# The second layer's recurrent unit, gates, norm and rotation done between the units of its input product

**Trace summary.** How to read it: one execution, slowest core, us unless ns; L and a number is a source line. 1 busy time by engine, 2 the same in 40 slices (tenths; PEclk the granted TensorE clock), 3 DMA queues, 4 the chain that set the end, 5 groups by cost and what they waited for, 6 DMA issues and landing times.

```text
span 3670.3 us, 63061 instructions
## 1 busy us (share of the span) xinstructions
PE 3272.1 (89%) x23462; PEld 3054.3 (83%) x23462; DVE 1828.0 (50%) x2932; ACT 1365.5 (37%) x1923; POOL 55.5 (2%) x102
## 2 busy tenths in 40 slices
PE   8999986897899999999999825569878999999998
PEld 7999973796699999999999813349767999999998
DVE  4444642454465655565654345435445545454453
ACT  4344750344343333333343233224434333333332
POOL 0000000000000000000000001000000000000000
PEclk9999998997799999999999958869977999999999
DMA  5444439642355555464544302065324444444442
GB/s 208 149 139 146 143 124 331 240 150 82 120 178 186 180 175 192 165 206 165 185 157 161 134 18 99 26 205 182 126 82 149 161 160 160 162 160 166 161 163 106
DMA packets 100099, 568.99 MB, mean 155 GB/s; under 512 B 12098, under 2 KB 13250, under 8 KB 46002
## 3 DMA queue, kind: packets, MB, share of 16 engines
q1 hardware_dynamic: 87842, 521.07, 41.3%
q0 software_dynamic: 8720, 37.94, 3.1%
q10 hardware_dynamic: 3456, 8.91, 0.7%
HBM read 552.10 MB, written 15.76 MB: 155 GB/s over the span
## 4 chain that ended last, share of the span: by engine, by line
PE 85%; DVE 4%; ACT 4%; DMA 3%; issue 2%; SPq 1%; DVEq 0%; ACTq 0%; POOL 0%; POOLq 0%
PE ps L566 25%; PE ps L567 24%; PE ps L573 24%; DMA ring<-in_dil_v 1%; PE ps L1366 1%; PE ps L1379 1%; PE ps L767 1%; PE ps L489 1%; DMA ring<-in_dil_k 1%; PE ps L1138 1%; ACT arena L1601 0%; PE ps L1254 0%; PE ps L1237 0%; PE ps L1767 0%; PE ps L977 0%
## 5 line engine op out<-in xcount | busy, mean ns | idle before, releaser
L566 PE MATMUL ps<-x_hi,w_hi 128*128 128x288 f32 (+1 forms) x4560 | 1259.1, 301 | 32.0 <-DVE x_lo L528 20.3
L567 PE MATMUL ps<-x_lo,w_hi 128*128 128x288 f32 (+1 forms) x4560 | 1245.4, 299 | 0.0
L541 ACT ACTIVATE w_hi<-ring 128x1024 fp32r<-128x1024 f32 (+1 forms) x842 | 858.2, 1039 | 958.6 <-PE ps L573 949.0
L549 DVE TENSOR_TENSOR w_lo<-ring,w_hi 128x1024 fp32r<-128x1024 f32 (+1 forms) x842 | 975.3, 1199 | 49.4 <-ACT w_hi L541 49.4
L566 PEld LDWEIGHTS ps<-x_hi,w_hi 128*128 128x128 f32 x4560 | 873.5, 192 | 46.2 <-issue 24.7
L567 PEld LDWEIGHTS ps<-x_lo,w_hi 128*128 128x128 f32 x4560 | 876.9, 192 | 1.8
L573 PE MATMUL ps<-x_hi,w_lo 128*128 128x288 f32 (+1 forms) x4560 | 709.0, 298 | 0.0
L573 PEld LDWEIGHTS ps<-x_hi,w_lo 128*128 128x128 f32 x4560 | 649.4, 190 | 0.0
L566 PE MATMUL ps<-hid_hi,w_hi 128*128 128x288 f32 x2048 | 557.3, 297 | 16.0 <-DVE hid_lo L702 16.0
L567 PE MATMUL ps<-hid_lo,w_hi 128*128 128x288 f32 x2048 | 555.2, 297 | 0.0
L566 PEld LDWEIGHTS ps<-hid_hi,w_hi 128*128 128x128 f32 x2048 | 386.6, 189 | 17.8 <-issue 17.8
(11 more groups left out here) (371 smaller groups left out, 2259.2 us busy)
## 6 DMA issues: line engine op xcount, KB each, us to landing
ring<-in_mlp SPq DMA_DIRECT2D x256, 1024.0 KB, 4.8
ring<-in_ev_w_in SPq DMA_DIRECT2D x56, 1024.0 KB, 5.1
ring<-in_od_w_in SPq DMA_DIRECT2D x37, 1024.0 KB, 4.8
ring<-in_w_out SPq DMA_DIRECT2D x32, 1024.0 KB, 4.9
ring<-in_dil_k SPq DMA_DIRECT2D x32, 640.0 KB, 5.7
ring<-in_dil_v SPq DMA_DIRECT2D x32, 640.0 KB, 6.0
ring<-in_mem_w_kv SPq DMA_DIRECT2D x16, 1024.0 KB, 4.8
cmp_pages<-in_cmp POOLq DMA_DIRECT2D x64, 256.0 KB, 2.9
```

The source lines that it names most:

```text
L541: act.activation(WH[:, (w.chunk + c) % CHUNKS, 0:cw], slot(w.seg, j)[:, half * CH:half * CH + cw], ACT.Copy).then_inc(w_hi, 1)
L549: dve.tensor_tensor(WL[:, (w.chunk + c) % CHUNKS, 0:cw], slot(w.seg, j)[:, half * CH:half * CH + cw], WH[:, (w.chunk + c) % CHUNKS, 0:cw]. ...
L566: pe.matmul(bank, h, hi[:, half * kc + k, 0:cols], start=(half == 0 and k == 0), stop=False)
L567: pe.matmul(bank, h, lo[:, half * kc + k, 0:cols], start=False, stop=False)
```

**Starting point.**

| what | value |
|---|---|
| median of 3 runs | 3670.06 us (3666.41 to 3671.2) |
| the profiled execution, its span | 3671.91 us, 3670.3 us |
| PE, DVE, ACT busy over the span | 89%, 50%, 37% |
| granted clock over the span | 0.927 |
| PE / DVE / ACT busy, clock in 2100 to 2150 us | 9.94 / 21.65 / 9.06 us of 50, 0.54 |
| the same in 2150 to 2208 us | 9.74 / 25.52 / 21.57 us of 58, 0.50 |
| the same in 2208 to 2247 us | 20.73 / 25.09 / 16.73 us of 39, 0.85 |
| the same in 2257 to 2330 us | 48.65 / 35.92 / 24.73 us of 73, 0.83 |

**Computes.**

```python
p = rmsnorm(x) @ od_w_in              # q, k_cmp, v_cmp, k_slc, v_slc, k_win, v_win, gates, lx, ly
q, k = rope(rmsnorm(q) * g), ...      # 8 query heads, 2 x 3 key heads: 14 tiles of 128 channels
gates = sigmoid(gates)                # 3 per head
c = conv4(lx) + b                     # 4 taps in time, 8 blocks of 128 channels
r, i = sigmoid(c @ w_a + b_a), sigmoid(c @ w_i + b_i)     # block-diagonal, 8 blocks
a = exp(-8 * softplus(-lam) * r)
h[t] = a * h[t-1] + sqrt(1 - a * a) * i * c
out = concat(attention(q, k, v, gates), h * gelu(ly)) @ od_w_out
```

**Patch.** The product's units come in another order: the gates' tile first, then the 8 of `lx`, the 8 of `ly`, then queries, keys and values. The weights in memory are laid out in that order. Each engine's loop over units is written out, and carries pieces of the later work in its slots: the recurrent blocks in slots 2 to 17, its whole-row steps in 18 to 29, and the norm and rotation of one tile in each of slots 24 to 36, of two in the last. The 14 tiles' rates are taken one by one (`Ln`, then `Exp`, for each), before it was all `Ln` and one `Exp`. The block weights are read where GpSimd's queue loads them and no longer copied. The stores of `lx` and `lru_h` and the two table loads behind them still wait for the end of the product.

```diff
--- before.py
+++ after.py
+OD_ORDER = [GT] + list(range(LX, LX + 8)) + list(range(LY, LY + 8)) + list(range(LX))
 ...
-            s.lru_seg = ring.segment(1)
-            s.lru = stage("lru", H)
-            s.prep = [(stage("prep", H), NQ, G_OD), (stage("prep", G), KCM, G_OD + H), (stage("prep", G), KSL, G_OD + 10),
-                      (stage("prep", G), KWN, G_OD + 12)]
+            s.prep = []
 ...
+        l_w, l_xin, l_xc = (bigf[:, 10 * T + a_:10 * T + b_] for a_, b_ in ((0, 2048), (2048, 2051 + LW), (2051 + LW, 2051 + 2 * LW)))
+        l_a = bigf[:, 11 * T:11 * T + H * LW].rearrange("p (h t) -> p h t", h=H)
+        htf = HT[:, :, :].rearrange("p k t -> p (k t)")
+        l_inv, l_par, l_sp, l_s = (htf[:, a_:b_] for a_, b_ in ((0, 2496), (2496, 2816), (2816, 2880), (2880, 2888)))
+        QTILES = list(range(NQ, NQ + H)) + [KCM, KCM + 1, KSL, KSL + 1, KWN, KWN + 1]
+        QRUN = [0] * H + [1, 1, 2, 2, 3, 3]
+        QGAIN = [G_OD + i for i in range(14)]
+        MIXED = 2 * H
+        QSLOT = list(range(24, 37)) + [36]
 ...
+        def odd_act(act, w):
+            def squares(p):
+                act.wait_ge(tile_free, w.tile + 4 + OD_ORDER.index(QTILES[p]) + 1)
+                act.activation(q_sq[p % 2], BIG[:, QTILES[p], :], ACT.Square).then_inc(sem("mix_sq"), 1)
+
+            def rates(p):
+                act.wait_ge(sem("mix_sum"), MIXED + p + 1)
+                if p > 1:
+                    act.wait_ge(sem("mix_prep"), MIXED + p - 1)
+                act.activation(q_rs[p % 2], PS[:, 6 + p % 2, 0:T], ACT.Ln, scale=1.0 / HD, bias=EPSC).then_inc(sem("mix_ln"), 1)
+                act.wait_ge(sem("mix_ln"), MIXED + p + 1)
+                act.activation(q_rs[p % 2], q_rs[p % 2], ACT.Exp, scale=-0.5).then_inc(sem("mix_rstd"), 1)
+            for u in range(w.n):
+                if u + w.ahead < w.n:
+                    weights_act(act, w, u + w.ahead, 0)
 ...
+                if u >= 3 and u % 2 == 1 and u < 3 + 2 * H:
+                    h = (u - 3) // 2
+                    act.wait_ge(sem("lru_mm"), h + 1)
+                    act.activation(l_r[:, h, :], PS[:, 4, 0:LW], ACT.Sigmoid, bias=l_par[:, L_BA + h:L_BA + h + 1])
+                    act.activation(l_i[:, h, :], PS[:, 5, 0:LW], ACT.Sigmoid, bias=l_par[:, L_BI + h:L_BI + h + 1]).then_inc(sem("lru_sig"), 1)
+                if u == 18:
+                    act.wait_ge(sem("lru_la"), 1 + H)
+                    act.activation(l_a[:, :, :], l_r[:, :, :], ACT.Exp).then_inc(sem("lru_exp"), 1)
 ...
+                if u == 22:
+                    act.wait_ge(tile_free, w.tile + 4 + OD_ORDER.index(LY + H - 1) + 1)
+                    ly = BIG[:, LY:LY + H, :]
+                    act.activation(ly, ly, ACT.Gelu_apprx_tanh).then_inc(sem("lru_gelu"), 1)
+                if u == 23:
+                    act.wait_ge(sem("lru_b2"), 1)
+                    act.activation(l_r[:, :, :], l_r[:, :, :], ACT.Sqrt).then_inc(sem("lru_sqrt"), 1)
+                if u == 23:
+                    squares(0)
+                for p in range(14):
+                    if QSLOT[p] == u:
+                        rates(p)
+                        if p + 1 < 14:
+                            squares(p + 1)
 ...
+        def odd_pe(pe, w, groups):
+            for u in range(w.n):
+                unit_pe(pe, w, u, 0, XH, XL, T, groups)
+                if u == 1:
+                    pe.wait_ge(tile_free, w.tile + 5)
+                    for i, w_ in ((0, P), (1, P), (2, NS)):
+                        mm = pe.matmul(PS[0:w_, 6, i * 24:(i + 1) * 24], BIG[0:24, GT, i * P:i * P + w_], IDENT[0:24, 0:24], start=True, stop=True)
+                    mm.then_inc(sem("gate_rows"), 1)
+                if u >= 3 and u % 2 == 1 and u < 3 + 2 * H:
+                    h = (u - 3) // 2
+                    pe.wait_ge(sem("lru_xc"), h + 1)
+                    if h:
+                        pe.wait_ge(sem("lru_sig"), h)
+                    pe.matmul(PS[:, 4, 0:LW], l_w[:, h * P:(h + 1) * P], l_xc, start=True, stop=True)
+                    pe.matmul(PS[:, 5, 0:LW], l_w[:, (H + h) * P:(H + h + 1) * P], l_xc, start=True, stop=True).then_inc(sem("lru_mm"), 1)
+                for p in range(14):
+                    if QSLOT[p] == u:
+                        if p == 0:
+                            pe.wait_ge(sem("mix_rotation"), 2)
+                            pe.wait_ge(sem("lru_sig"), H)
+                            pe.wait_ge(sem("gate_exp"), 1)
+                        if p > 1:
+                            pe.wait_ge(sem("mix_prep"), MIXED + p - 1)
+                        pe.wait_ge(sem("mix_sq"), MIXED + p + 1)
+                        pe.matmul(PS[:, 4 + p % 2, 0:T], q_rot[QRUN[p]], BIG[:, QTILES[p], :], start=True, stop=True).then_inc(sem("mix_rot"), 1)
+                        pe.matmul(PS[:, 6 + p % 2, 0:T], ONES, q_sq[p % 2], start=True, stop=True).then_inc(sem("mix_sum"), 1)
+        def odd_dve(dve, chain, w, st):
 ...
+            def prepared(p):
+                tile = BIG[:, QTILES[p], :]
+                dve.wait_ge(sem("mix_rot"), MIXED + p + 1)
+                dve.tensor_tensor(q_t2, PS[:, 4 + p % 2, 0:T], SIND[:, 0:T], ALU.mult)
+                chain(dve.scalar_tensor_tensor(out=q_t1, in0=tile, scalar=GAIN[:, QGAIN[p]:QGAIN[p] + 1], in1=COSD[:, 0:T], op0=ALU.mult, op1=ALU.mult))
+                chain(dve.tensor_tensor(tile, q_t1, q_t2, ALU.add))
+                dve.wait_ge(sem("mix_rstd"), MIXED + p + 1)
+                dve.tensor_tensor(tile, tile, q_rs[p % 2], ALU.mult).then_inc(sem("mix_prep"), 1)
 ...
+            for u in range(w.n):
+                dve.wait_ge(w_used, multiplied(w, u, 0))
+                if u == 28:
+                    dve.wait_ge(sem("lru_scan"), 2)
+                dve.tensor_tensor(BIG[:, OD_ORDER[u], :], PS[:, (w.tile + u) % 4, 0:T], RMS[:, 0:T], ALU.mult).then_inc(tile_free, 1)
+                if u + w.ahead < w.n:
+                    weights_dve(dve, w, u + w.ahead, 0)
+                if u == 1:
+                    log_rates()
+                if u >= 2 and u % 2 == 0 and u < 2 + 2 * H:
+                    dve.wait_ge(tile_free, w.tile + 4 + u)
+                    if u > 2:
+                        dve.wait_ge(sem("lru_la"), 1 + (u - 2) // 2)
+                    convolved((u - 2) // 2)
+                if u >= 3 and u % 2 == 1 and u < 3 + 2 * H:
+                    gated((u - 3) // 2)
+                if u == 3:
+                    gates()
+                if u == 22:
+                    dve.wait_ge(sem("lru_inv"), 1)
+                    dve.scalar_tensor_tensor(out=flat[2], in0=flat[2], scalar=2.0, in1=l_inv, op0=ALU.mult, op1=ALU.mult).then_inc(sem("lru_b2"), 1)
+                if u == 23:
+                    dve.wait_ge(sem("lru_b2"), 1)
+                    for i in range(4):
+                        ins = dve.tensor_scalar(q_rot[i], ROT32, GAIN[:, QGAIN[QRUN.index(i)]:QGAIN[QRUN.index(i)] + 1], None, ALU.mult)
+                    ins.then_inc(sem("mix_rotation"), 1)
+                if u == 24:
+                    dve.wait_ge(sem("lru_sqrt"), 1)
+                    chain(dve.tensor_tensor(flat[1], flat[1], flat[2], ALU.mult))
+                if u == 25:
+                    dve.memset(l_a[:, :, 0:1], 0.0)
+                    h0 = l_par[:, L_H0:L_H0 + H * NB].rearrange("p (h b) -> p h b", h=H)
+                    for t in range(3):
+                        dve.memset(sa[:, :, :, t], 0.0)
+                        ins = dve.tensor_copy(si[:, :, :, t], h0)
+                    chain(ins)
+                if u in (26, 27):
+                    scanned(u - 26)
+                if u == 28:
+                    dve.wait_ge(sem("lru_gelu"), 1)
+                    dve.tensor_tensor(HT[:, H:2 * H, 0:TP], l_r[:, :, 0:TP], BIG[:, LY:LY + H, 0:TP], ALU.mult)
+                if u == 29:
+                    for b in range(NB):
+                        ins = dve.tensor_tensor(HT[:, H:2 * H, TP + b * TS:TP + (b + 1) * TS], sr[:, :, b, 3:7],
+                                                BIG[:, LY:LY + H, TP + b * TS:TP + (b + 1) * TS], ALU.mult)
+                    ins.then_inc(sem("lru_done"), 1)
+                for p in range(14):
+                    if QSLOT[p] == u:
+                        prepared(p)
 ...
-            after_tiles(pool, od.w_in)
+            pool.wait_ge(x_lo, 25)
             pool.dma_start(l_par, a["lru_par"]).then_inc(tables_in, 16)
+            pool.dma_start(l_w, a["lru_w"]).then_inc(tables_in, 16)
             pool.wait_ge(sem("gates"), 1)
 ...
+            after_tiles(pool, od.w_in)
+            pool.dma_start(o["lx"], BIG[:, LX:LX + H, :]).then_inc(outs_out, 16)
+            pool.wait_ge(sem("lru_done"), 1)
+            pool.dma_start(o["lru_h"], l_r[:, :, :]).then_inc(outs_out, 16)
+            pool.wait_ge(outs_out, out_value["lru"])
+            pool.dma_start(ODT[:, 0:N_PWT], a["nsa_tab"]).then_inc(tables_in, 16)
```

(147 more changed lines are left out.)

**Effect.** New time over old: 0.9695, so faster.

The changed kernel takes 3557.91 us (median of 4 runs, 3556.7 to 3558.3) against 3670.18 us before, a ratio of 0.9695 with a 95% interval of 0.9679 to 0.9712: 112 us faster. The prediction said faster, 3575 us, and at least 3560.

What follows compares the result with a forecast made beforehand. TensorE was taken to pace the input product, with a serial 156.5 us behind it at stake. 156.5 - 27 (matmuls) - 9 (waits) - 25 (tail) = 95 us saved, 3670 - 95 = 3575 us, range 3560 to 3592.

Steps and rivals of the forecast that it cites:

- What was at stake: From the last unit's end to the compressed values' copy: everything serial, 156.5 us, TensorE nearly idle; only this stretch could be saved.
- the moved work fits: In the product's 37 units: DVE has about 150 us left for about 72 moved, ACT more for its 47.
- what the moved work costs in the product: Between the product's units: TensorE's own matmuls, about 27 us, and waits at slot boundaries, about 9 us.
- Matmuls: TensorE's pairs between units, about 0.6 us per matmul: 8 blocks x 1.2, 14 tiles x 1.2, gates' six; about 27 us.
- Waits at slot boundaries: In the product's slots: taps behind eviction and weights overrun a unit, 0.5 us per block; first slots another 4; about 9 us.
- The tail: After the last unit: stores about 10 us, tables about 7, compressed keys 3.3, copy 1.5, cache fetch contending; about 25 us.
- ScalarE's table loads: In the norm slots: loads before each Ln and Exp, about 3.5 us per tile with them, hide in a 6.4 us unit.
- The attention behind it: After the compressed values' copy: the attention should be unchanged.

**Why the prediction was right in kind and 17 us too high.**

**What was at stake.** The prediction said that from the last unit's eviction to the attention everything is serial, 156.5 us, that TensorE alone sets the product's pace, and that the moved work fits into the idle time of the other engines. This is what happened, and it is the main cause of the outcome: with the work between the units, the stretch behind the product takes 28.8 us in place of 156.2, and the product 252.5 us in place of 231.2, together 106 us less. With all the pieces put behind the product again, unit order and written-out form kept, the kernel took 3686.04 us, 0.5% over the one before. So the gain is the placing's. Two things make a slot cheap: the wait for other engines runs out under the next unit's matmuls, and TensorE is at clock 1.00 there, where the recurrent unit behind the product had 0.54 and 0.50 and the norms 0.85.

A recurrent block costs TensorE 1.06 us in a slot, against 8.28 us for a round of the loop before. A norm tile costs it 0.98 us in a slot. In the kernel before a tile took 2.7 us (38.1 us for 14), so a slot won 1.7 us of it. In the new form, with a logarithm and an exponent for each tile, it would take 5.03 us behind the product. With only the 14 norms put back there, in that form, the kernel took 3596.11 us.

The Trainium skill, in "TensorE: Matmul & The Clock Gate", Part 1 on the HAM clock gate, lists two states, 2.4 GHz and 1.2 GHz. The traces agree: a stretch at 1.00 is at the first, one at 0.50 at the second, and the 0.85 of the norms comes of a stretch at 1.00 (2218 to 2235 us) between two at 0.74 and 0.73, which are read here as means over both levels.

**The step that missed: what the moved work costs in the product, 36 us predicted, 21.3 measured.** It had two terms, TensorE's own matmuls and waits at the boundaries of slots.

- Matmuls, 27 us predicted. The chain has 8 x 1.06 + 12 x 0.98 + 0.72 for the gates = 21.0 us, which leaves 0.3 us of the growth. I had rounded a matmul pair up from the half-clock row (1.05 us is 0.53 at full clock, I took 0.6), and I counted all 14 norm tiles in the product when the last two stand in the tail, which I had priced apart.
- Waits at slot boundaries, 9 us predicted, none measured (its own terms, 8 x 0.5 and 4, give 8). In the product TensorE's list of waits is empty. I had put a slot of VectorE with the four taps at 6.8 us, just over a unit. This is the timeline of VectorE in such a slot: start, duration, instruction, and the idle time before it.

```profile
1912.83 0.46 DVE L1595 TENSOR_TENSOR big<-ps,rms 128x288 f32<-128x288 f32 x1 [4.07 <-PE ps L571]
1913.20 2.35 DVE L547 TENSOR_TENSOR w_lo<-ring,w_hi 128x1024 fp32r<-128x1024 f32 x2
1915.47 0.29 DVE L1549 COPY big<-big 128x256 f32<-128x256 f32 x1
...
1915.97 0.44 DVE L1554 TENSOR_SCALAR big<-big,ht 128x312 f32<-128x312 f32 x1
1916.45 1.70 DVE L1556 SCALAR_TENSOR_TENSOR big<-big,ht 128x312 f32<-128x312 f32 x3
```

It is done 5.3 us after it began, and the next unit ends at 1919.22, 1.07 us later. Eviction and weights take 2.7 us, not 3.5. The trace of the kernel before has the same 2.7 us in its product, so this was a misreading and not an effect of the change:

```profile
2087.28 0.46 DVE L642 TENSOR_TENSOR big<-ps,rms 128x288 f32<-128x288 f32 x1 [3.70 <-PE ps L573]
2087.66 2.35 DVE L549 TENSOR_TENSOR w_lo<-ring,w_hi 128x1024 fp32r<-128x1024 f32 x2
```

The taps with their copies take 2.7 us, not 3.3: the chained multiply-adds start 0.58 us apart, in the loop before it was 0.70. There the addresses came from a register, and the chain has a piece of 0.07 us of the sequencer (`DVEq L1494`) between each two of them, which is missing in the written-out form.

**The tail, 25 us predicted, 28.8 measured.** The mechanism was right: the stores of `lx` and `lru_h` now stand behind the last unit, the tables behind them. Moving only these DMAs ahead cut the tail to 17.6 us and the kernel to 3545.84 us. The size was 4 us short. The prediction's terms, 10 us of store, 7 of tables, 3.3 of compressed keys and 1.5 to the copy, are 21.8, and its 25 leaves 3 for contention. The store of `lru_h` took 13.74 us and the last table load 8.05, 4.8 more; in the kernel before the latter was

```profile
big<-in_pw POOLq DMA_DIRECT2D x1, 64.0 KB, 7.0
```

About 2 us more stand between the last eviction, the store and the loads (1.34 us from 2109.89 to 2111.23, then 0.28 and 0.52), for which there was no term. The cache fetch ran beside this store in the kernel before too, where it took 10.0 us; new beside it was the store of `lx`. Issued ahead of the end of the product the store took 7.9 us.

**What moved where nothing was changed.** With the product's growth and the tail as measured, the sum gives 156 - 21 - 29 = 106 us, or 3564 us, 11 us lower than forecast and still inside the stated range. The medians differ by 112 us and the traces by 113.6; the 7.5 us of the traces beyond the 106 are 11.5 us less before the product and 4 us more behind the stretch. The prediction had nothing for this, and it held the range's lower end too close: these last 6 us are no step of its mechanism, and they are within what two traces of one kernel differ by. A second trace of the kernel before reached the product 16 us earlier than the first, with not a line changed, and needed 8 us more in the rest; against this trace the changed kernel is 105.4 us shorter (3662.1 and 3556.7), which is what the two touched stretches give. Part of the first lies in the dilated attention, which waits for cache loads and took 97 to 104 us over six traces. What makes the loads of one execution slower than those of another stays open, and so does the scatter of the rest.

**ScalarE's table loads** were said to hide, and did. This timeline of ScalarE after is one slot with a norm tile:

```profile
2087.66 1.06 ACT L539 ACTIVATE w_hi<-ring 128x1024 fp32r<-128x1024 f32 x1 [1.50 <-PE ps L571]
2088.73 1.28 ACT L1452 ACT_TABLE_LOAD   x1
2090.03 0.50 ACT L1452 ACTIVATE ht<-ps,scl 128x288 f32<-128x288 f32 x1
2090.55 1.28 ACT L1454 ACT_TABLE_LOAD   x1
2091.84 0.45 ACT L1454 ACTIVATE ht<-ht 128x288 f32<-128x288 f32 x1
```

The logarithm and the exponent need a load each, 28 for the 14 tiles. The new form of the norms was thus the worse one for serial work (71 us for the 14 tiles behind the product, where the old form took 38) and costs nothing in the slots, since ScalarE still waited 1.50 us for TensorE in this very slot. The Trainium skill, in "ScalarE: Activation LUTs", section "What ACT_TABLE_LOAD costs", gives 1283 ns for a load, which this trace shows too, and about 1380 ns more to drain, which it doesn't: the logarithm ends at 2090.53 and the exponent starts at 2091.84, 1.31 us later.

**The attention behind it** was said to stay as it is. From the copy of the compressed values to the end the kernel after took 1418.0 us, within the 1414.0 to 1421.7 of the two traces of the one before.

**What to carry to other kernels.**

Where a serial stretch of short dependent steps follows a product that one engine fills, put the steps between the product's units, and price each by what the filled engine itself has to do for it, at the rates of the dense stretch; here the waits and the other engines' time cost nothing, with VectorE busy for 64% of the product and ScalarE for 59%. Then look at what was hidden behind the stretch that is gone: here two stores and the table loads behind them came onto the path and cost 12 us, until they too began as soon as their data was there. And before reading a difference of two traces as the change's, compare the parts that it did not touch.

**What the runs showed of the hardware.**

- TensorE's granted clock was 1.00 in the dense product and 0.52 in the norms behind it, where it was busy for 29.62 us of 68. The same pair of matmuls took 0.98 us on the chain at the one and 2.27 us at the other, more than twice as long.
- Chained multiply-adds of VectorE on 128x312 elements started 0.58 us apart with fixed addresses and 0.70 us apart with addresses from a register.
- One store of 1248 KB landed in 7.9 us beside loads of weights, in 10.0 us beside a cache fetch, and in 13.7 us beside that fetch and a second store.
- One program's time to the same instant differed by 16 us between two executions (1868.9 and 1853.0 us), while the product (231.2 us) and the stretch behind it (156.2 us) repeated to 0.1 us.
